# Waits at their instructions, and a pair's weights as two products in six buffers

## The chip, the cores and the metric

The kernel runs on one core of a Trainium2 chip. The metric is the time of one execution on the device, in microseconds (us). A core has five engines that run their own instruction streams and meet at semaphores: TensorE (PE; its weight loads are PEld in the rows), VectorE (DVE), ScalarE (ACT), GpSimd (POOL) and SyncE (SP). Sixteen DMA engines move data between HBM and on-chip memory; SP issues plain transfers here and POOL issues indirect ones.

## The reference

One layer of a hybrid model over 128 prompt tokens and 512 latent tokens, width 1024, all in float32. First a token mixer: adaLN-modulated RMSNorm, a bidirectional diagonal state-space scan over one half of the channels and a short convolution over the other, an output projection, a residual. Then the part in which this kernel spends most of its time, a retrieval of single-neuron experts:

```python
q = (xb @ w_query).reshape(TOKEN_BLOCK, PEER_HEADS, 2, PEER_DQ // 2)      # 128 tokens, 8 heads
s = jnp.einsum("thse,sne->thsn", q, sk)                                   # scores on 2 x 128 keys
s1, i1 = lax.top_k(s[:, :, 0], PEER_TOPK)                                 # 16 best of each half
s2, i2 = lax.top_k(s[:, :, 1], PEER_TOPK)
cand = s1[..., :, None] + s2[..., None, :]                                # 256 sums
top, pos = lax.top_k(cand, PEER_TOPK)
idx = ...                                                                 # i1 * 128 + i2 at pos
gate = jax.nn.softmax(top, axis=-1)
hid = jnp.einsum("thkd,td->thk", expert_u[idx], xb)
act = jax.nn.gelu(hid) * gate
out = jnp.einsum("thk,thkd->td", act, expert_v[idx])
```

The experts are 16384 rows of expert_u and of expert_v, each of 1024 floats. Residual and final RMSNorm follow.

## The kernel before

The mixer takes the first fifth of the run. The retrieval goes over 5 blocks of 128 tokens, 8 heads in each: 40 groups (G), and in each group k = 0 to 15, the 16 chosen experts of every token. The table holds a row of expert_u and a row of expert_v side by side, 8 KB together. One indirect transfer of 128 rows (1 MB) brings four experts of each of 32 tokens, so k and the 128 partitions of a transfer cover 128 tokens times 16; h2r has four tiles of the tokens, repeated to match.

For each G and k, in the order of the code:

- POOL (last loop, L1904 to L1915) issues the gather into the next slot of a ring: 8 slots, and 11 from number 100 on. Ahead of it stand the wait for topk_done (new indices, k = 0 alone), the wait for v_done (TensorE has used the slot's previous rows), and a no-op that may not be fused, which carries these waits (L1913).
- VectorE (dot, L1721) waits for the landing (row_in) and makes the dot product of the first half of each row with its token: one custom instruction of 1024 elements and one that reads the sum.
- ScalarE (gelu, L1276) takes the gelu of a pair of sums.
- VectorE (weigh, L1731) makes the pair's weights: gel times gate (L1737), then, behind a wait on that product (act_done) and one for v_done (the buffer of two pairs ago, L1739), the product of the 128 x 32 matrix fold with both values (L1740) into wgt, two buffers.
- TensorE (add_rows, L857) multiplies the second half of the rows with these weights, four products of 512 columns (L867), adds in PSUM, and raises v_done twice.

weigh for the pair k - 2, k - 1 stands behind dot(k) for even k. During group G VectorE also makes the top-k of group G + 1, in stages ahead of the dots of k = 0 to 5 and 8 (topk_stage L1715, experts_and_gates L1698, take_experts L1708). Chain (L79) is the helper that counts this engine's own instructions in a semaphore and waits for the count; with hold it puts a no-op that may not be fused behind the wait, which then carries it. TensorE turns the chosen indices and gates (spread_experts, L848), waiting for gi_ready.

Between these, in program order on each engine, stand the latent tokens' mixer (groups 0 to 7), their query projections (query_lat L825, 16 products of 512 columns in two halves, groups 7 to 14) and scores, and the output of finished blocks. TensorE, VectorE and ScalarE each work strictly in the order of their own stream. An instruction of the program carries one wait; a second wait stands as an instruction of its own.

cond (L212) holds the conditioning vectors; its last reader is the modulation product (L517), over at 152 us. dcol (L208) is read by L1186 at 103 us.

## Time and profile before

| | us |
|---|---|
| median of 3 runs | 1942.64 |
| lowest, highest | 1942.29, 1944.19 |
| profiled execution, its time | 1939.85 |
| profiled execution, its span from first to last instruction | 1938.1 |

| engine | busy us | share of the span |
|---|---|---|
| TensorE, products | 1196.4 | 62% |
| TensorE, weight loads | 473.1 | 24% |
| VectorE | 1418.3 | 73% |
| ScalarE | 373.2 | 19% |
| POOL | 720.4 | 37% |

The page moves 753 MB by DMA, 671 of them by POOL's gathers. Waits, no-ops and DMA-issuing instructions of SP are not counted in the page's numbers of instructions. A row of the timeline gives the start, the duration, the engine, the line, the operation and in brackets how long the engine sat idle before it and whom it waited for. The DMA share of a window is the mean busy share of the sixteen engines as their packets' times add up; packets of one engine overlap a little, so a full window reads 1.01.

### The profile page before, as it was taken

The page shows a single profiled execution, that of the slowest core. Times are in us where ns is not written, and L with a number is a line of the kernel's source. Part 1 is how long each engine was busy: PE and PEld are TensorE (multiplying, and loading weights), DVE is VectorE, ACT ScalarE, POOL GpSimd, SP SyncE. Part 2 cuts the span into 40 slices and gives each one's busy share as a digit, 9 for nine tenths or more (in the row PEclk, how much of TensorE's full clock was granted, in tenths as well). Part 3 has the DMA queues.
Part 4 walks back from the last instruction along what each step waited for, and adds up shares of the span by engine and source line. Part 5 has one row for each costly group of instructions (what it writes and reads, how often), then busy time and mean ns, then how long its engine had stood idle before and what let it go on. Part 6 is the DMA issues. An engine that isn't in the chain of part 4 may idle for free.

```text
span 1938.1 us, 22600 instructions
## 1 busy us (share of the span) xinstructions
PE 1196.4 (62%) x7716; PEld 473.1 (24%) x7716; DVE 1418.3 (73%) x3894; ACT 373.2 (19%) x845; POOL 720.4 (37%) x666
## 2 busy tenths in 40 slices
PE   6999898999767777774643434453444454444434
PEld 3569643444322322220210000111000010111001
DVE  8968567777766776668777777777777778877775
ACT  5142341221122111111210011121111011111010
POOL 0000233343533433335444444444444444344441
PEclk9999899999878877775655555565555565555555
DMA  9855699999999999999999999999999999999994
GB/s 373 328 200 199 277 391 400 374 414 417 385 421 378 409 421 417 396 397 401 421 421 423 421 421 421 421 421 420 420 418 413 420 410 400 421 419 417 414 416 192
DMA packets 120979, 753.25 MB, mean 389 GB/s; under 512 B 12240, under 2 KB 27856, under 8 KB 33568
## 3 DMA queue, kind: packets, MB, share of 16 engines
q0 software_dynamic: 92160, 671.13, 84.2%
q1 hardware_dynamic: 28704, 80.69, 11.0%
q8 instruction: 60, 0.98, 0.2%
q14 instruction: 55, 0.45, 0.1%
HBM read 749.12 MB, written 11.04 MB: 392 GB/s over the span
## 4 chain that ended last, share of the span: by engine, by line
DMA 31%; PE 30%; DVE 26%; issue 11%; ACT 2%; POOL 0%; SPq 0%; DVEq 0%; POOLq 0%; ACTq 0%
DMA r<-table,gidx 20%; DMA mix_r<-table,gidx 8%; DVE r L1728 8%; PE bank L867 7%; PE bank L835 6%; PE bank L972 3%; PE bank L985 2%; DMA r<-w_u 2%; DVE mix_r L1728 2%; DVE wgt L1740 1%; PE bank L802 1%; PE bank L565 1%; DVE r L1695 1%; DVE i L1669 1%; DVE r L1670 1%
## 5 line engine op out<-in xcount | busy, mean ns | idle before, releaser
L1914 POOL DMA_INDIRECT r<-table,gidx x542 | 604.6, 1115 | 887.8 <-PE bank L867 712.6
L867 PE MATMUL bank<-r,wgt 128*32 128x512 f32 x2168 | 494.0, 914 | 577.4 <-DVE wgt L1740 577.2
L1728 DVE CUSTOM_DVE_ANT_0 r<-r 128x1024 f32<-128x1024 f32 x542 | 659.2, 1224 | 212.8 <-DMA r<-table,gidx 198.8
L867 PEld LDWEIGHTS bank<-r,wgt 128*32 128x32 f32 x2168 | 56.4, 130 | 884.1 <-DVE wgt L1740 844.8
L1278 ACT ACTIVATE r<-r 128x2 f32<-128x2 f32 x320 | 65.1, 204 | 1016.0 <-DVE r L1728 1015.5
L867 PE MATMUL bank<-mix_r,wgt 128*32 128x512 f32 x392 | 131.2, 971 | 123.6 <-DVE wgt L1740 123.6
L1914 POOL DMA_INDIRECT mix_r<-table,gidx x98 | 107.8, 1100 | 138.3 <-PE bank L867 114.7
L1728 DVE CUSTOM_DVE_ANT_0 mix_r<-mix_r,r 128x1024 f32<-128x1024 f32 x98 | 119.6, 1224 | 41.5 <-DMA mix_r<-table,gidx 39.0
L1737 DVE TENSOR_TENSOR r<-r 128x2 f32<-128x2 f32 x320 | 50.3, 157 | 118.9 <-ACT r L1278 118.9
L835 PE MATMUL bank<-hT_r,r 128*128 128x512 f32 x256 | 120.8, 627 | 0.9 <-ACT hT_r L1132 0.9
L1740 DVE TENSOR_TENSOR wgt<-fold,r 128x64 f32<-128x64 f32 x320 | 72.0, 225 | 11.1
L835 PEld LDWEIGHTS bank<-hT_r,r 128*128 128x128 f32 x256 | 50.2, 201 | 75.8 <-issue 75.8
L1278 ACT ACT_TABLE_LOAD x51 | 65.4, 1283 | 0.9
L985 PE MATMUL bank<-mix_r,r 128*128 128x512 f32 x128 | 61.0, 619 | 0.0
L867 PEld LDWEIGHTS bank<-mix_r,wgt 128*32 128x32 f32 x392 | 14.2, 135 | 186.3 <-DVE wgt L1740 178.3
L972 PE MATMUL bank<-hT_r,r 128*128 128x512 f32 x128 | 59.1, 604 | 0.0
L853 PEld LDWEIGHTS bank<-r,ident 128*32 128x32 f32 x1280 | 43.1, 139 | 46.7 <-DVE r L1706 39.9
L1728 DVE DVE_READ_ACCUMULATOR2_ANT r<- 128x1 f32 x640 | 53.0, 83 | 0.0
L1274 ACT ACT_TABLE_LOAD x40 | 51.3, 1283 | 0.7
L892 PE MATMUL bank<-mix_r,modrow 128*128 128x512 f32 x80 | 46.9, 723 | 3.2 <-ACT r L1293 1.9
L853 PE MATMUL bank<-r,ident 128*32 128x8 f32 x1280 | 46.8, 195 | 1.5 <-DVE r L1706 1.5
L1668 DVE MAX8 r<-r 128x8 f32<-128x128 f32 x80 | 19.4, 284 | 23.4 <-ACT r L1270 15.9
(360 smaller groups left out, 1508.1 us busy)
## 6 DMA issues: line engine op xcount, KB each, us to landing
r<-w_mod SPq DMA_DIRECT2D x24, 1024.0 KB, 9.8
r<-wq_heads SPq DMA_DIRECT2D x14, 1024.0 KB, 8.0
r<-table,gidx POOLq DMA_INDIRECT x542, 17.5
wq_heads<-w_query SPq DMA_DIRECT2D x8, 1024.0 KB, 11.6
r<-w_tiles SPq DMA_DIRECT2D x12, 512.0 KB, 8.2
x_r<-w_tiles SPq DMA_DIRECT2D x10, 512.0 KB, 5.9
hT_r<-xT SPq DMA_DIRECT2D x4, 640.0 KB, 6.1
r<-w_u SPq DMA_DIRECT2D x1, 2048.0 KB, 30.4
```

The costliest lines, as they stand in the source:

```text
L835: last = mm(bank[2 + h][:, :], wqb[:, k, h * P:(h + 1) * P], hT[:, k, CTX:T], start=(k == 0), stop=(k == KD - 1))
L853: last = mm(bank[3][TG * s:TG * s + TG, 8 * tg:8 * tg + 8], ident[:, TG * tg:TG * tg + TG], gi[:, :, 4 * s:4 * s + 4], start=True, stop=True)
L867: last = mm(bank[ACC[b % 2][h]][to:to + TG, :], wgt[:, g % 2, e, :], rows[SLOT[G * TOPK + k]][:, D + h * 512:D + (h + 1) * 512], start=(G ...
L892: last = mm(bank[at[h]][:, :], modrow[:, tg // 2, tg % 2 * P:(tg % 2 + 1) * P], h2tok[:, 512 * h:512 * h + 512], start=True, stop=True)
L972: last = mm(bank[(4, 5, 7)[r]][:, :], wtl[(tile + 2) % 3][:, k, :], hT[:, k, CTX:T], start=(k == 0), stop=(k == KD - 1))
L985: last = mm(bank[OUT_BANK[m % 3]][:, :], woA[:, m % 4, k, :], mixl[:, k, :], start=(k == 0), stop=(k == KD - 1))
L1274: A(e16, top, ACT.Exp, bias=small[:, 0:1], accum_out=small[:, 1:2]).then_inc(exp_done, 1)
L1278: A(gel[:, par, 2 * g:2 * g + 2], hid[:, par, 2 * g:2 * g + 2], ACT.Gelu_apprx_tanh).then_inc(gelu_done, 1)
L1728: V.tensor_tensor_reduce(row, row, h2r[tg], 1.0, 0.0, ALU.mult, ALU.add, hid[:, par, k:k + 1]).then_inc(dot_done, 1)
L1737: wl(tt(a, a, gate[:, par, 2 * g:2 * g + 2], ALU.mult))
L1740: tt(wgt[:, g % 2, :, :], fold[:, :].rearrange("p (a m) -> p a m", a=1).broadcast_to([P, 2, TG]), a.rearrange("p (g m) -> p g m", m=1).bro ...
L1914: G_.indirect_dma_start(rows[SLOT[j]], None, table, bass.IndirectOffsetOnAxis(gidx[:, e, k:k + 1], 0)).then_inc(row_in[SLOT[j]], 16)
```

## The change

- On POOL the no-op ahead of each gather is gone: a wait stands at the gather itself.
- In the top-k chain on VectorE three no-ops of a group are gone (behind L1670, L1680 and L1683). Waits for the chain's own count at the end of a stage stand at the beginning of the next one, behind the dot between them; the wait for cand_ready moves from next_sums to match_places. The two instructions of L1694 are one, a product with the constants 128 and 1 that two memsets put into dcol ahead of the first chain. The wait for gi_mm ahead of L1703 is gone, and gi_ready is raised by L1703 and by L1706, so TensorE waits for twice the count.
- A pair's weights are two instructions, each the product of fold, gel (a scalar per partition) and gate, of 128 x 32, with no wait between them and none for v_done. They go by turns to six places: the two of wgt and four in cond.

```diff
--- before.py
+++ after.py
@@ -82,13 +82,17 @@
     def __init__(self, eng, sem, base=0):
         self.eng, self.sem, self.n, self.base = eng, sem, 0, base
 
-    def __call__(self, *instructions, hold=False):
+    def __call__(self, *instructions, hold=False, wait=True):
         for ins in instructions:
             self.n += 1
             ins.then_inc(self.sem, 1)
-        self.eng.wait_ge(self.sem, self.n + self.base)
+        if wait:
+            self.wait()
         if hold:
             self.eng.nop(nofuse=True)
+
+    def wait(self):
+        self.eng.wait_ge(self.sem, self.n + self.base)
 
 
 def build(nc, xT, condT, cols, w_mod, w_u, w_tiles, w_o, ssm, bc, dskip, skT, w_query, table, y_out, st_out, kfull):
@@ -231,6 +235,12 @@
         pos = sb("pos", [P, TOPK], U32)
         ab = sb("ab", [P, TOPK, 2], U32)
         gidx = sb("gidx", [P, 2, TOPK], U32)
+
+        late_weights = cond[:, :, :].rearrange("p (s e) m -> p s e m", e=2)
+
+        def pair_weights(n):
+
+            return wgt[:, n % 6] if n % 6 < 2 else late_weights[:, n % 6 - 2]
 
         def col(a, n=1):
             return colv[:, a:a + n]
@@ -344,7 +354,6 @@
         h2c_ready = sem("h2c_ready")
         dot_done = sem("dot_done")
         gelu_done = sem("gelu_done")
-        act_done = sem("act_done")
         wgt_ready = sem("wgt_ready")
         v_done = sem("v_done")
         peer_ev = sem("peer_ev")
@@ -847,7 +856,7 @@
 
             def spread_experts(t):
 
-                pe.wait_ge(gi_ready, t + 1)
+                pe.wait_ge(gi_ready, 2 * (t + 1))
                 for s in range(4):
                     for tg in range(NTG):
                         last = mm(bank[3][TG * s:TG * s + TG, 8 * tg:8 * tg + 8], ident[:, TG * tg:TG * tg + TG], gi[:, :, 4 * s:4 * s + 4],
@@ -864,7 +873,7 @@
                     for e in range(2):
                         k = 2 * g + e
                         to = TG * ((k + 2 * h) % NTG)
-                        last = mm(bank[ACC[b % 2][h]][to:to + TG, :], wgt[:, g % 2, e, :], rows[SLOT[G * TOPK + k]][:, D + h * 512:D + (h + 1) * 512],
+                        last = mm(bank[ACC[b % 2][h]][to:to + TG, :], pair_weights(NPR * G + g)[:, e, :], rows[SLOT[G * TOPK + k]][:, D + h * 512:D + (h + 1) * 512],
                                   start=(G % HEADS == 0 and k < NTG), stop=(G % HEADS == HEADS - 1 and k >= TOPK - NTG))
                         if h:
                             last.then_inc(v_done, 1)
@@ -1656,7 +1665,7 @@
             for k in range(KS, KD):
                 last = ts(hT[:, k, 0:CTX], hT[:, k, 0:CTX], gs[:, k, 0:1], modT[:, 3 * KD + k, 0:1], ALU.mult, ALU.add)
             last.then_inc(xsc_ready, 1)
-            NT = 25
+            NT = 23
 
             def best_keys(cl, t):
 
@@ -1667,40 +1676,42 @@
                 src = sc if t < NQC else scst[:, h8, b - 2, :].rearrange("p (h n) -> p h n", h=2)
                 cl(*[V.max(m16[:, h, 0:8], src[:, h, :]) for h in range(2)], hold=True)
                 cl(*[V.max_index(i16[:, h, 0:8], m16[:, h, 0:8], src[:, h, :]) for h in range(2)],
-                   *[V.match_replace(sc2[:, h, :], m16[:, h, 0:8], src[:, h, :], NEG) for h in range(2)], hold=True)
+                   *[V.match_replace(sc2[:, h, :], m16[:, h, 0:8], src[:, h, :], NEG) for h in range(2)], wait=False)
 
             def next_keys(cl, t):
 
+                cl.wait()
                 cl(*[V.max(m16[:, h, 8:16], sc2[:, h, :]) for h in range(2)], hold=True)
-                cl(*[V.max_index(i16[:, h, 8:16], m16[:, h, 8:16], sc2[:, h, :]) for h in range(2)])
+                cl(*[V.max_index(i16[:, h, 8:16], m16[:, h, 8:16], sc2[:, h, :]) for h in range(2)], wait=False)
 
             def best_sums(cl, t):
 
                 c2 = cand.rearrange("p (a b) -> p a b", a=TOPK)
+                cl.wait()
                 cl(tt(c2, m16[:, 0, :].rearrange("p (a b) -> p a b", b=1).broadcast_to([P, TOPK, TOPK]),
-                      m16[:, 1, :].rearrange("p (a b) -> p a b", a=1).broadcast_to([P, TOPK, TOPK]), ALU.add), hold=True)
+                      m16[:, 1, :].rearrange("p (a b) -> p a b", a=1).broadcast_to([P, TOPK, TOPK]), ALU.add))
                 cl(V.max(top[:, 0:8], cand), hold=True)
-                cl(V.max_index(pos[:, 0:8], top[:, 0:8], cand), V.match_replace(cand2, top[:, 0:8], cand, NEG), hold=True)
+                cl(V.max_index(pos[:, 0:8], top[:, 0:8], cand), V.match_replace(cand2, top[:, 0:8], cand, NEG), wait=False)
 
             def next_sums(cl, t):
 
+                cl.wait()
                 cl(V.max(top[:, 8:16], cand2), ts(small[:, 0:1], top[:, 0:1], -1.0, None, ALU.mult), hold=True)
                 V.max_index(pos[:, 8:16], top[:, 8:16], cand2).then_inc(cand_ready, 1)
+
+            def match_places(cl, t):
+
                 dve.wait_ge(cand_ready, t + 1)
-
-            def match_places(cl, t):
-
                 cl(ts(ab[:, :, 0], pos[:, :], 4, None, ALU.logical_shift_right), ts(ab[:, :, 1], pos[:, :], 15, None, ALU.bitwise_and),
-                   ts(i12[:, 0, :], i16[:, 0, :], float(NKEY), None, ALU.mult), V.tensor_copy(i12[:, 1, :], i16[:, 1, :]))
+                   tt(i12, i16[:, :, :], key_step, ALU.mult))
                 cl(tt(e4, ab[:, :, :].rearrange("p k (h j) -> p k h j", j=1).broadcast_to([P, TOPK, 2, TOPK]),
-                      iota[:, :].rearrange("p (k h j) -> p k h j", k=1, h=1).broadcast_to([P, TOPK, 2, TOPK]), ALU.is_equal))
+                      iota[:, :].rearrange("p (k h j) -> p k h j", k=1, h=1).broadcast_to([P, TOPK, 2, TOPK]), ALU.is_equal), wait=False)
 
             def experts_and_gates(cl, t, par):
 
+                cl.wait()
                 cl(tt(e4, e4, i12.rearrange("p (k h) j -> p k h j", k=1).broadcast_to([P, TOPK, 2, TOPK]), ALU.mult))
-                if t:
-                    dve.wait_ge(gi_mm, t)
-                cl(V.tensor_reduce(gi[:, 1, :], eq.rearrange("p (k x) -> p k x", k=TOPK), AX.X, ALU.add))
+                V.tensor_reduce(gi[:, 1, :], eq.rearrange("p (k x) -> p k x", k=TOPK), AX.X, ALU.add).then_inc(gi_ready, 1)
                 dve.wait_ge(exp_done, t + 1)
                 cl(V.reciprocal(small[:, 3:4], small[:, 1:2]))
                 ts(gi[:, 0, :], e16, small[:, 3:4], None, ALU.mult).then_inc(gi_ready, 1)
@@ -1717,6 +1728,7 @@
                 (best_keys, next_keys, best_sums, next_sums, match_places)[n](cl, t)
 
             e4 = eq.rearrange("p (k h j) -> p k h j", k=TOPK, h=2)
+            key_step = dcol[:, 0:2].rearrange("p (h j) -> p h j", j=1).broadcast_to([P, 2, TOPK])
 
             def dot(G, par, k):
 
@@ -1731,14 +1743,11 @@
             def weigh(G, par, g):
 
                 n = NPR * G + g
-                wl = Chain(dve, act_done, n)
                 dve.wait_ge(gelu_done, n + 1)
-                a = gel[:, par, 2 * g:2 * g + 2]
-                wl(tt(a, a, gate[:, par, 2 * g:2 * g + 2], ALU.mult))
-                if n >= 2:
-                    dve.wait_ge(v_done, 2 * (n - 1))
-                tt(wgt[:, g % 2, :, :], fold[:, :].rearrange("p (a m) -> p a m", a=1).broadcast_to([P, 2, TG]),
-                   a.rearrange("p (g m) -> p g m", m=1).broadcast_to([P, 2, TG]), ALU.mult).then_inc(wgt_ready, 1)
+                for e in range(2):
+                    k = 2 * g + e
+                    last = stt(pair_weights(n)[:, e, :], fold[:, :], gel[:, par, k:k + 1], gate[:, par, k:k + 1].broadcast_to([P, TG]), ALU.mult, ALU.mult)
+                last.then_inc(wgt_ready, 1)
 
             pk = peer.rearrange("p (k t) -> p k t", k=KD)
             nf = colv[:, COL_NF:COL_NF + KD].rearrange("p (k a) -> p k a", a=1).broadcast_to([P, KD, P])
@@ -1816,15 +1825,17 @@
                        ALU.mult).then_inc(xsl_ready, 1)
 
             cl = Chain(dve, topk_seq)
+            dve.wait_ge(dm_ready, 1)
+            cl(V.memset(dcol[:, 0:1], float(NKEY)), V.memset(dcol[:, 1:2], 1.0), wait=False)
             for n in range(5):
                 topk_stage(cl, 0, 0, n)
             experts_and_gates(cl, 0, 0)
             take_experts(cl, 0, 0)
-            assert cl.n == NT, cl.n
+            assert cl.n == NT + 2, cl.n
             for G in range(NALL):
                 b, head = G // HEADS, G % HEADS
                 e, t = G % 2, G + 1
-                cl = Chain(dve, topk_seq, t * NT)
+                cl = Chain(dve, topk_seq, t * NT + 2)
                 k0 = 0 if G else 2
                 for k in range(TOPK):
                     if t < NALL:
@@ -1910,7 +1921,6 @@
                         pool.wait_ge(v_done, PREV[j] + 1)
                     elif SLOT[j] >= SLOTS:
                         pool.wait_ge(zol_mm, KD)
-                    pool.nop(nofuse=True)
                     G_.indirect_dma_start(rows[SLOT[j]], None, table,
                                           bass.IndirectOffsetOnAxis(gidx[:, e, k:k + 1], 0)).then_inc(row_in[SLOT[j]], 16)
     return nc
```

## Rows read from the trace of the kernel before

**Rows 1.** The page of the kernel before: busy time, DMA queues

```profile
PE 1196.4 (62%) x7716; PEld 473.1 (24%) x7716; DVE 1418.3 (73%) x3894; ACT 373.2 (19%) x845; POOL 720.4 (37%) x666
...
q0 software_dynamic: 92160, 671.13, 84.2%
...
q8 instruction: 60, 0.98, 0.2%
q14 instruction: 55, 0.45, 0.1%
```

**Rows 2.** Windows: busy PE, PEld, DVE, ACT, POOL; clock, DMA share, GB/s

```profile
300.00:420.00 120.00, 109.01 (x552) 51.09 (x550) 83.00 (x217) 24.09 (x50) 43.30 (x40) 1.00 0.98 391
...
800.00:900.00 100.00, 70.94 (x352) 23.82 (x344) 69.97 (x197) 14.02 (x38) 40.98 (x37) 0.70 0.97 394
...
960.00:1200.00 240.00, 102.94 (x600) 21.42 (x592) 181.58 (x508) 29.66 (x73) 106.67 (x94) 0.51 1.01 421
...
1911.00:1920.00 9.00, 3.15 (x16) 0.20 (x8) 5.45 (x12) 0.41 (x2) 0.00 (x0) 0.50 0.06 26
```

**Rows 3.** The list of waits: engine, line <- whom; us, times, longest

```profile
POOL r L1914 <- PE bank L867: 712.6, 239, 10.0
...
ACT r L1263 <- PE bank L835: 125.9, 16, 9.1
```

**Rows 4.** Timeline of the tail: start, us, engine, line, operation [idle before]

```profile
1903.06 0.94 POOL L1914 DMA_INDIRECT r<-table,gidx  x1 [2.31 <-PE bank L867]
...
1920.97 1.23 DVE L1728 CUSTOM_DVE_ANT_0 r<-r 128x1024 f32<-128x1024 f32 x1 [0.89 <-DMA r<-table,gidx]
...
1922.47 0.16 DVE L1737 TENSOR_TENSOR r<-r 128x2 f32<-128x2 f32 x1 [0.27 <-ACT r L1278]
1922.67 0.23 DVE L1740 TENSOR_TENSOR wgt<-fold,r 128x64 f32<-128x64 f32 x1
```

**Rows 5.** Timeline of VectorE alone in the steady part: the dots

```profile
1135.20 1.23 DVE L1728 CUSTOM_DVE_ANT_0 r<-r 128x1024 f32<-128x1024 f32 x1 [1.25 <-DMA r<-table,gidx]
...
1137.69 1.23 DVE L1728 CUSTOM_DVE_ANT_0 r<-r 128x1024 f32<-128x1024 f32 x1 [0.92 <-DMA r<-table,gidx]
...
1141.14 1.23 DVE L1728 CUSTOM_DVE_ANT_0 mix_r<-mix_r,r 128x1024 f32<-128x1024 f32 x1 [2.21 <-DMA mix_r<-table,gidx]
```

**Rows 6.** Timeline around a query projection, POOL and TensorE

```profile
736.53 1.06 PE L867 MATMUL bank<-r,wgt 128*32 128x512 f32 x8
...
738.39 1.34 POOL L1914 DMA_INDIRECT r<-table,gidx  x1 [5.48 <-PE bank L867]
...
740.03 0.94 POOL L1914 DMA_INDIRECT r<-table,gidx  x1 [0.30 <-issue]
```

**Rows 7.** DMA queues between 1138.9 and 1139.4 us

```profile
q14 instruction: 1, 0.01, 4.2%
```

**Rows 8.** DMA queues between 967 and 1921 us

```profile
q14 instruction: 27, 0.22, 0.1%
```

**Rows 9.** Groups of VectorE by line: count, busy us, mean ns, idle before

```profile
L1740 DVE TENSOR_TENSOR wgt<-fold,r 128x64 f32<-128x64 f32 x320 | 72.0, 225 | 11.1
...
L1737 DVE TENSOR_TENSOR r<-r 128x2 f32<-128x2 f32 x320 | 50.3, 157 | 118.9 <-ACT r L1278 118.9
...
L1706 DVE TENSOR_SCALAR r<-r,small 128x16 f32<-128x16 f32 x40 | 9.4, 234 | 1.4
```

**Rows 10.** Timeline of the first top-k chain and the first gather

```profile
202.92 0.49 DVE L1668 MAX8 r<-r 128x8 f32<-128x128 f32 x2 [4.50 <-ACT r L1259]
...
206.01 0.43 DVE L1680 TENSOR_TENSOR r<-r 128x256 f32<-128x256 f32 x1
...
206.54 0.43 DVE L1682 MAX8 r<-r 128x8 f32<-128x256 f32 x1
...
209.17 0.25 DVE L1693 TENSOR_SCALAR ab<-pos 128x16 uint32<-128x16 uint32 x2
...
214.83 1.12 POOL L1914 DMA_INDIRECT r<-table,gidx  x1 [49.38 <-DVE gidx L1713]
```

## The prediction

> **What bounds the kernel now.** I read the page first, then the windows by stage, then who waits for whom, then the timeline at four places. The run has two halves. Up to about 217 us the DMA queues are used in bursts and TensorE's chain leads. From there to 1921 us the kernel gathers 640 blocks of 128 expert rows, 1 MB each, and these are 84% of all DMA time [rows 1]. In that half the DMA share of a window is never under 0.97 before 1905 us, and TensorE, VectorE and ScalarE all have room [rows 2]. POOL waits 713 us for the slots that L867 frees [rows 3], but that wait costs nothing while gathers stand in the queue: one issued at 1903.06 us is the last, and its dot starts only at 1920.97, 18 us later, with seven others in front of it [rows 4]. So the floor is 640 blocks at 2.49 us, the distance of two dots in the steady part (1135.20 to 1137.69 [rows 5]).
>
> Two things stand on that floor. First, the transfers run dry for short moments before 960 us. A full window reads 1.01; 300 to 420 us reads 0.98 and 800 to 900 reads 0.97 [rows 2]. (1.01 - 0.98) x 120 + 0.04 x 100 is 7.6 us, and the other six windows up to 960 us lie within 0.02 of full and add about 4: some 12 us of idle transfer. Its cause is that TensorE works strictly in order: a query projection of some 8 us (L835; 125.9 / 16) stands in front of the next L867, and ScalarE waits for that projection ahead of its gelus, 16 times [rows 3, 6]. Second, the sixteen DMA engines are not equal at the end. From 1911 to 1920 us the share is 0.06 and the rate 26 GB/s, which is one engine of sixteen (421 / 16 = 26) [rows 2]: fifteen have finished and one is about 9 us behind. A gather has landed only when all sixteen have, so that one engine sets the second half.
>
> Why is it behind? The dots of the steady part start 2.49 us apart, and once in a while 3.45 us (1137.69 to 1141.14, where VectorE waits 2.21 us for the landing and not 1.25 or 0.92) [rows 5]. At that place the DMA view has one packet of the instruction queue q14 [rows 7]. 
>
> **The change, part by part.** Everything is counted against the profiled execution: its span is 1938.1 us and its time 1939.85; the median of the runs is 1942.64, 2.8 above it. I take the differences over to the median unchanged.
>
> *Fewer instructions to fetch.* On VectorE a head loses: the separate wait for v_done in each of 8 weights (8), three no-ops in the top-k chain (3), the second wait in front of three dots (3), the second waits at L1702 and L1704 (2), and one of the two instructions of L1694 (1). That is 17 of 105, 88 left. Of the 19 steps 19 x 88 / 105 = 15.9 stay: 3.1 x 0.95 = 2.9 us off the second half. In the 17 heads before 960 us two more fetches go, but there the engine that falls behind is caught up with whenever the queue runs dry, so I take half of 2 x 0.95: 1.0 us (bounds 0 and 2). POOL loses its no-op in front of each gather, 594 in all, so its fetches halve; q14 has 27 packets in this stretch [rows 8], 19 of them VectorE's, and I see no wide step at the other eight, so that is worth nothing. The q14 total should fall from 55 packets to about 45.
>
> The Trainium skill speaks against this part: its page "Runtime: NRT & Kernel Launch", section "Instruction fetch mechanics", says that the sequencer fetches ahead over its own DMA queue and that crossing a block costs one tail bump, mostly hidden. For VectorE the trace agrees, which never stalls on it; what is not hidden is the time on a DMA engine that is full. By the page this part would be 0 and not 3.9 us.
>
> *Shorter way from landing to free slot.* Now two instructions make a pair's weights: L1737 (157 ns) and L1740 (225 ns) [rows 9]; in the tail the first starts at 1922.47 and the second ends at 1922.90 [rows 4], 0.43 us. The new ones are two products of 128 x 32 with a per-partition scalar and don't depend on each other. The trace has none of that shape: the nearest from below is L1737's 157 ns, from above L1706's 234 ns, which has a scalar read per partition [rows 9]; the second can start 0.08 us after the first (the pair of L1693, 0.25 us for two of 0.17 [rows 10]) or, at worst, when the first ends. So 0.24 to 0.47 us; I take 0.35, nearer to the overlapped end because independent instructions of this chain do overlap: 0.08 us saved (bounds -0.04 and 0.19). POOL's no-op is priced by VectorE's: behind an instruction of the held kind the next starts 0.10 us after its end (206.44 to 206.54), behind a plain wait 0.035 us (L1740's idle, 11.1 / 320) [rows 9, 10], so 0.06 us; it can be zero, and up to 0.3, the gap between two gathers of which the second waits for nothing (0.30 in the row of 740.03 [rows 6]), if the no-op makes all of it. This matters only where the transfers run dry: 16 times behind L835 and, by the same reading, some 6 times before 540 us, 22 in all. After a projection the first gather follows TensorE (736.53 + 1.06 to 738.39 [rows 6]) and gains POOL's share alone. I take 22 x 0.06 + 8 x 0.08 = 2.0 us (bounds: -0.4 and 8). Elsewhere it only makes a gather wait longer in the queue.
>
> *The wait for v_done in front of the weights goes, and six buffers come.* Worth nothing: no row has VectorE waiting for TensorE there; L1740's idle time is 11.1 us over 320 and has no releaser [rows 9]. Nothing new is late behind it, since PE takes the weights in the same order.
>
> *The head of the chain.* The first top-k stands wholly on the path to the first gather. It loses three held no-ops (3 x 0.06) and one short instruction (0.08): 0.3 us. The two new memsets and the wait for dm_ready lie in the 4.50 us in which VectorE waits for the first scores [rows 10]; were that cover gone they would cost some 0.2 us. Later top-k chains lose the same but are not on the path; for them gi_ready comes in two steps, and the second, which TensorE needs, is where it was. Moving the waits for topk_seq and cand_ready behind a dot puts nothing new in front of anyone: what they guard is read only in the next stage.
>
> *The tail.* The last pair's weights are on the path: 0.1 us.
>
> Sum: 2.9 + 1.0 + 2.0 + 0.3 + 0.1 = 6.3 us, so 1939.85 becomes about 1933.6, and the median 1936.4.
>
> On the no-ops the Trainium skill has a second rule, "VectorE: DVE Perf Modes", section "The DRAIN you can't avoid": a semaphore after each operation costs nothing extra. By it the 0.3 us at the head would be 0.1. The rows disagree for the held kind, where a no-op carries the wait.
>
> **The rivals.**
> *The stream is all there is (1941 to 1942.5).* If the wide steps come with the fetch but not from VectorE's, or the freed time is eaten by the other fifteen engines, and the dry moments are TensorE's alone, then 0.3 + 0.1 + 22 x 0.02 = 0.8 us stay: 1941.8. For it: the share is 1.01 for half the run [rows 2]. Against it: the share of 0.06 in the last 9 us, which says that fifteen engines have 9 us to spare. The Trainium skill's "Runtime: NRT & Kernel Launch", as told above, comes out here too.
> *The gather is dearer with its wait on itself (1949).* The place is POOL's gather in the dry moments. If the chip starts preparing a gather only when the wait on it is over, where a no-op in front let it be ready, each such gather comes later. With 0.5 us (the difference between POOL's 0.8 us from TensorE's end and the 0.3 us between two gathers) it is 22 x 0.5 = 11 us, less 3.9 for the fetches and 0.4: 1942.64 + 6.7 = 1949. It would show as slower by 0.2% from (3.9 + 4.3) / 22 = 0.37 us on. Nothing in the trace excludes it: no gather there carries its own wait.
> *The dry moments close further (1929).* If the no-op makes the whole 0.30 us between gathers, 22 x 0.3 + 8 x 0.19 = 8.1 us in place of 2.0: 1930.3; with the fetches' upper bound 1929.3.
> *The change doesn't do what it says:* the wait might still stand as an instruction of its own before each gather. Then POOL's share is 0 and the sum 5.0: 1937.6, within the forecast's own range.
>
> **How the numbers follow.** Forecast 0.56, its own range 1932 to 1939.5 (the bounds of the first two parts); the stream alone 0.24; dearer gathers 0.11; dry moments closed 0.09. A measurement of this kernel can tell about 0.2%, 3.9 us, from no change. Faster by more than that is below 1938.8: nearly all of the forecast (0.49) and 0.09, so 0.58. Slower by more is above 1946.5: 0.08. The rest is 0.34. The range reaches from 1930, which takes in most of the closing case, to 1944, which takes in the stream alone and the mild half of the dearer gathers.
>
> **What would show it.** In the changed kernel's profile: q14 at about 45 packets; wide steps of the dots 58 us apart and not 49, 16 of them after 967 us; the stretch from 967 us to the last landing 3 us shorter for the same gathers; the share of 0.06 at the end lasting some 6 us and not 9; the share of 800 to 900 us up from 0.97 only by a few thousandths; the first gather issued 0.3 us earlier, at about 214.5. The distance from TensorE's end to POOL's gather (now 0.8 us) decides between the forecast and the dearer gathers. I am wrong if the second half is as long as before while VectorE's fetches are fewer, or if the dry moments grow.

## The result and the profile after

The kernel after takes 1924.35 us (median of 6 runs, 1921.9 to 1928.34) beside 1943.41 us for the kernel before in the same session: a ratio of 0.9913, 95% interval 0.9897 to 0.9929. The gain is 17 us by the ratio and 19 by the medians. The prediction was 6.3 us, and its range ended at 1930. The direction was right, the size was wrong by a factor of about three.

The page of the kernel after, the lines that answer to [rows 1] and the new weights:

```profile
span 1926.5 us, 21346 instructions
...
PE 1192.1 (62%) x7716; PEld 472.7 (25%) x7716; DVE 1405.5 (73%) x3856; ACT 373.3 (19%) x845; POOL 782.5 (41%) x666
...
q8 instruction: 60, 0.98, 0.2%
q14 instruction: 46, 0.38, 0.0%
...
L1749 DVE SCALAR_TENSOR_TENSOR cond<-fold,r 128x32 f32<-128x32 f32 x424 | 87.4, 247 | 75.0 <-ACT r L1287 75.0
```

The instruction queue q14 fell from 55 packets to 46 (45 were expected). A pair's weights, two products of 247 ns that overlap, take 0.41 us where the old two instructions took 0.43 [rows 4]; 0.35 was expected.

The windows of after that answer to [rows 2], with the same columns, the tail's taken over the last stretch in which one DMA engine works alone:

```profile
300.00:420.00 120.00, 110.12 (x561) 51.33 (x559) 83.60 (x220) 24.23 (x50) 43.89 (x40) 1.00 1.00 401
800.00:900.00 100.00, 69.99 (x316) 23.27 (x312) 68.37 (x197) 13.81 (x37) 47.96 (x41) 0.70 0.99 400
960.00:1200.00 240.00, 99.29 (x588) 19.72 (x592) 181.35 (x508) 31.25 (x75) 116.03 (x95) 0.51 1.01 422
...
1898.00:1909.00 11.00, 4.38 (x20) 0.60 (x24) 6.19 (x16) 0.41 (x2) 0.00 (x0) 0.50 0.06 26
```

Both windows that were short of transfers are fuller: 0.98 became 1.00 and 0.97 became 0.99. The prediction let the second rise by a few thousandths only. The steady part (422 GB/s, was 421) had nothing to gain per block. At the end one engine is 11 us behind (it was about 10 in the kernel before), where 6 were expected.

POOL's gather behind TensorE in the steady part of after (start, us, engine, line, operation, idle before):

```profile
1499.26 1.06 PE L876 MATMUL bank<-r,cond 128*32 128x512 f32 x1
...
1500.63 0.94 POOL L1924 DMA_INDIRECT r<-table,gidx  x1 [1.80 <-PE bank L876]
```

From TensorE's end (1499.26 + 1.06) to the gather it is 0.31 us now and was 0.80 [rows 6]. So the no-op had cost 0.49 us, not 0.06, each time. The first gather shows it too: it is issued 11.27 us after the first top-k starts and was 11.91 us after it. That it comes at 215.16 us and not at 214.5, as forecast, is because the first top-k itself started 1 us later in this execution.

Where the gain lies, by two marks that every trace has: the start of the first top-k chain, and the start of the chain of group 17 (about 940 us, where the dry half ends).

| profiled execution | first chain to chain 17 | chain 17 to the end |
|---|---|---|
| before | 742.2 | 993.0 |
| before without POOL's no-op | 741.2 | 993.2 |
| before with the new weights | 741.4 | 991.8 |
| after | 733.1 | 989.5 |
| after with the no-op back | 730.3 | 989.1 |
| before with the new top-k chain | 730.7 | 990.2 |

The mean of three old chains is 741.6 and 992.7, that of three new ones 731.4 and 989.6: 10.2 us come from the dry half and 3.1 from the second, where the prediction had 3.3 (1.0, 2.0 and the head's 0.3) and 3.0. These are 13.3 of the 17 us. The profiled executions of the three old kernels lie 0.4 to 3.6 us under their medians, that of after 3.9 above its own, so the rest can't be placed.

### The profile page after: what moved, and what is told of

Its sections match the earlier page's. It is cut to its first block, busy times and chain, and to the rows that moved or that the text cites. A ratio compares the mean times of both kernels' runs of the same rounds, so it can differ in the third digit from the quotient of the medians.

```text
span 1926.5 us, 21346 instructions
## 1 busy us (share of the span) xinstructions
PE 1192.1 (62%) x7716; PEld 472.7 (25%) x7716; DVE 1405.5 (73%) x3856; ACT 373.3 (19%) x845; POOL 782.5 (41%) x666
## 4 chain that ended last, share of the span: by engine, by line
DMA 40%; PE 32%; DVE 23%; issue 2%; ACT 1%; POOL 1%; SPq 0%; DVEq 0%; POOLq 0%; ACTq 0%
DMA r<-table,gidx 28%; DVE r L1740 9%; DMA mix_r<-table,gidx 9%; PE bank L876 7%; PE bank L844 6%; PE bank L981 3%; PE bank L994 2%; DVE mix_r L1740 2%; DMA r<-w_u 2%; DVE cond L1749 1%; PE bank L811 1%; POOL r L1924 1%; DMA r<-w_mod 1%; PE bank L673 1%; DVE i L1678 1%
## 5 line engine op out<-in xcount | busy, mean ns | idle before, releaser
L1924 POOL DMA_INDIRECT r<-table,gidx x542 | 653.5, 1206 | 823.0 <-PE bank L876 682.3
L876 PE MATMUL bank<-r,cond 128*32 128x512 f32 x1432 | 328.0, 912 | 376.4 <-DVE cond L1749 376.1
L876 PE MATMUL bank<-r,wgt 128*32 128x512 f32 x736 | 167.3, 923 | 191.6 <-DVE wgt L1749 191.6
L876 PEld LDWEIGHTS bank<-r,cond 128*32 128x32 f32 x1432 | 37.3, 130 | 577.9 <-DVE cond L1749 555.1
L1924 POOL DMA_INDIRECT mix_r<-table,gidx x98 | 120.5, 1229 | 127.6 <-PE bank L876 108.8
L876 PE MATMUL bank<-mix_r,cond 128*32 128x512 f32 x264 | 91.3, 991 | 86.0 <-DVE cond L1749 86.0
L1749 DVE SCALAR_TENSOR_TENSOR cond<-fold,r 128x32 f32<-128x32 f32 x424 | 87.4, 247 | 75.0 <-ACT r L1287 75.0
L876 PEld LDWEIGHTS bank<-r,wgt 128*32 128x32 f32 x736 | 18.9, 130 | 294.4 <-DVE wgt L1749 278.3
L1749 DVE SCALAR_TENSOR_TENSOR wgt<-fold,r 128x32 f32<-128x32 f32 x216 | 44.5, 248 | 42.9 <-ACT r L1287 42.8
L876 PE MATMUL bank<-mix_r,wgt 128*32 128x512 f32 x128 | 40.8, 953 | 38.0 <-DVE wgt L1749 38.0
```

The costliest lines, as they stand in the source:

```text
L876: last = mm(bank[ACC[b % 2][h]][to:to + TG, :], pair_weights(NPR * G + g)[:, e, :], rows[SLOT[G * TOPK + k]][:, D + h * 512:D + (h + 1) * ...
L1749: last = stt(pair_weights(n)[:, e, :], fold[:, :], gel[:, par, k:k + 1], gate[:, par, k:k + 1].broadcast_to([P, TG]), ALU.mult, ALU.mult)
L1924: G_.indirect_dma_start(rows[SLOT[j]], None, table, bass.IndirectOffsetOnAxis(gidx[:, e, k:k + 1], 0)).then_inc(row_in[SLOT[j]], 16)
```

## Experiments: which part of the change

The first pair takes one part each way: the kernel before without POOL's no-op (e1), and the kernel after with it (e2).

```diff
-                    pool.nop(nofuse=True)                # e1, on before
+                    pool.nop(nofuse=True)                # e2, on after
                     G_.indirect_dma_start(rows[SLOT[j]], None, table,
```

> The kernel before with one edit: the no-op ahead of each gather is gone. Theory A (the no-op lies between a slot's release and the gather and is dear wherever the transfers have run dry): TensorE's end to POOL's gather falls from 0.80 to 0.31 us; some 22 dry moments x 0.49 = 11 us less, all of it before 960 us, about 1932; the stretch from the 265th landing to the last stays at 953.8 us. Theory B (the no-op is worth VectorE's 0.06 us and the gain came from VectorE's chain and weights): 1.3 us less, about 1942.

Measured: 1941.26 beside 1941.73, ratio 0.9997 (0.9986 to 1.0008).

> The changed kernel with the no-op ahead of each gather put back; VectorE's edits stay. Theory A: 11 us of the gain are lost, 4 to 6 us below the kernel before stay (about 1938), of them 3.7 in the second half by fewer instruction fetches. Theory B: at most 1.3 us are lost, about 1926.

Measured: 1925.82, ratio 0.9917 (0.99 to 0.9935), within its spread the kernel after.

The 0.49 us between TensorE and a gather is real: from the first top-k to the first gather it is 11.27 us in the first of the two and 11.90 in the second. In time it can't be told from nothing, in either direction (the first run's interval is 1.6 us slower to 2.7 us faster). So the 11 us that 22 dry moments of 0.49 us would give are excluded, and the rival of the dearer gather with them. A term as small as the 1.3 us in my sum is not.

The other two parts alone, on the kernel before: the weights (e3; `weigh`, `pair_weights` and L867 as in the diff), and the top-k chain (e4; `Chain`, the stages, gi_ready and key_step as in the diff).

> The kernel before with only the weights changed (two fused products, six places, no wait for v_done). Theory A: 8 instructions of 105 fewer to fetch per head, 1.4 us in the second half and some tenths in the first: about 1941.5; the time from the pair's gelu to its weights stays at 0.41 to 0.43 us. Rival C (the missing wait for v_done and six buffers let weights be made ahead while TensorE does a projection, and the dry moments shrink): 5 us less or more, before 960 us.

Measured: 1938.37, ratio 0.9988 (0.9977 to 0.9999): 2.3 us (0.2 to 4.5).

> The kernel before with only VectorE's top-k chain changed. Theory A: 9 instructions of 105 fewer to fetch per head, 1.5 us in the second half, 0.3 us at the head of the chain, some tenths between: about 1941. Rival D (a shorter top-k lets the dots of the dry half come earlier): 4 us less or more, before 960 us.

Measured: 1925.35, ratio 0.9914 (0.9895 to 0.9934): the whole gain within the interval. It comes from the part for which the prediction had 0.3 us at the head and a share of the fetches.

Next, the new chain in one half only (both with everything else of after; the lines that choose are shown):

```diff
+            def new(t):
+                return t <= 16        # f1;  t > 16 in f2
```

> The changed kernel, but with the top-k chain of before (no-ops, waits in front of the dots, two instructions for i12) from group 17 on; the new chain only in groups 0 to 16, the half in which the transfers run dry. Theory E (VectorE is the bound while it makes six dots and the top-k stages between them: 17.1 us for six transfers of 2.49; the deferred waits and missing no-ops take 1.15 us off that per head, slots come free earlier in front of a projection, and dry moments shrink): most of the gain is here, 8 to 10 us below the kernel before of some 1941.5, about 1932; the stretch from the 265th landing to the last is that of the kernel with only the weights changed, 952.8 us. Rival F (the gain is spread over all heads): half of it, about 1933 with the second half at 945 to 948 us. Rival G (it is in the instruction fetches of the second half): 1939.

Measured: 1927.8, ratio 0.9922 (0.9907 to 0.9938).

> The mirror image: the new chain only from group 17 on, the chain of before in groups 0 to 16. Theory E: only the fetches gain, 3 to 4 us in the second half (950 us from the 265th landing to the last), about 1938; up to the 265th landing as before. Rival G: 1926.

Measured: 1938.23, ratio 0.9979 (0.9966 to 0.9991).

The new chain up to group 16 is enough for 15 us by the ratio, all other parts being there; the new chain behind it leaves 4. But VectorE has room in that half: it is busy 83.0 us of 120 in the first window of [rows 2]. So the question became why a shorter chain matters there.

## Experiments: the fetches

The first test is of the part of the prediction that I trusted. 48 dead no-ops a group, in groups 16 to 39, stand late in the group where the engine has time; once on VectorE and once on ScalarE:

```diff
+                if n >= 16 * NPR and g in (3, 4, 5, 6):              # h1, in weigh
+                    for _ in range(12):
+                        dve.wait_ge(gelu_done, n + 1)
+                        dve.nop(nofuse=True)
+                if G >= 16 and g in (3, 4, 5, 6):                    # h2, in gelu
+                    for _ in range(12):
+                        act.wait_ge(dot_done, G * TOPK + 2 * g + 2)
+                        act.nop(nofuse=True)
```

> The changed kernel with 48 idle no-ops per group on VectorE in groups 16 to 39, twelve behind each of four weights late in the group where VectorE has slack. Theory J (VectorE's instruction fetches cost the last DMA engine 0.95 us each): 24 x 48 / 128 = 9 fetches more, 8.6 us more, all behind the 265th landing (950 becomes 959 us), the wide steps of the landings some 38 us apart, about 1933. Rival K (fetches are hidden; VectorE's time is slack there): 1924 to 1926.

Measured: 1933.98, ratio 0.9946 (0.9933 to 0.996).

> The changed kernel with the same 48 no-ops per group on ScalarE. The same nine fetches more in the count of q14, but ScalarE's fetches don't fall on the engine that is last. Theory J: within 1.5 us of the changed kernel, about 1925. If any instruction fetch costs the time, whoever's it is, 8 us more, about 1933.

Measured: 1925.36, ratio 0.9904 (0.9889 to 0.9919).

The DMA queues between 967 and 1911 us, first of after, then of each of the two, have for q14:

```profile
q14 instruction: 21, 0.17, 0.0%
```

```profile
q14 instruction: 30, 0.25, 0.1%
```

```profile
q14 instruction: 30, 0.25, 0.1%
```

Both fetch nine packets more; only VectorE's cost time: against the kernel after 9.6 us by the medians and 6.4 by the ratios, against its twin in the same session 8.6 and 8.2, and 9.4 from chain 17 to the end in the profiled executions (998.9 and 989.5). The landings of the first have 24 steps that are wider by 0.8 to 1.2 us, one per 39 us, and two by 0.7; those of the second have 16, one per 58 us, like after. In sum the wide steps are 24.5 us over the usual 2.49 in the first and 15.7 in the second. So each fetch of VectorE costs the gathers about 0.95 us. That it falls on the one DMA engine that is last, and those of ScalarE (and, by the pair e1 and e2, of POOL) on engines with time to spare, is inferred from these times; the traces don't name the engine of a packet. The Trainium skill says in "Runtime: NRT & Kernel Launch", section "Instruction fetch mechanics", that this is mostly hidden. For ScalarE that agrees; for VectorE nine fetches cost 6 to 10 us, and the measurement decides. The lag at the end doesn't count the fetches, as the prediction took it to. The first of the two runs has nine more and ends like the kernel after, with one engine alone for about 11 us:

```profile
1905.00:1915.00 10.00, 3.43 (x16) 0.20 (x8) 5.24 (x11) 0.41 (x2) 0.00 (x0) 0.50 0.06 25
```

## Experiments: work at one place or another of VectorE's order

If 1.1 us less on VectorE is worth something in the dry half, then 1.2 us more should cost something, and where it costs shows the path. An idle reduction of 1,024 elements goes into each group, ahead of one dot:

```diff
+                    if k == 3 and G <= 15:       # f4: k == 13;  m1: k == 8 and 6 <= G <= 13;  m2: k == 9, same groups
+                        V.tensor_reduce(spare[:, :], ident[:, :].rearrange("p (a t) -> p a t", a=1).broadcast_to([P, 8, P]), AX.X, ALU.add)
                     dot(G, e, k)
```

> The changed kernel with one idle reduction of 1024 elements (about 1.2 us, its result is not used) on VectorE ahead of the dot of k = 3 in groups 0 to 15, amid the top-k stages. Theory E: it takes back what the new chain gave in the dry half, 6 to 9 us above the changed kernel, about 1932. Rival H (what counts is the form of the chain, where waits stand, not VectorE's time): at most 2 us above it.

Measured: 1933.15, ratio 0.9954 (0.994 to 0.9968).

> The same reduction ahead of the dot of k = 13 in the same groups, where VectorE makes only dots and weights. Theory E: VectorE has slack there and the time stays within 2 us of the changed kernel, about 1925. If VectorE's whole time counted (not only that stretch), it would be as much as at k = 3.

Measured: 1922.08, ratio 0.9892 (0.9875 to 0.9909).

The same work costs 9 us at place 3 and nothing at place 13 (11 us apart in the same session). A backlog of VectorE would make both cost alike. The chain of waits says what is special about place 3. First the kernel before over one group of the projections (start, us, what; the sum of these pieces is the path):

```profile
785.16 0.50 DVE r L1668 x2
...
797.93 1.11 issue
...
806.55 0.24 DVE wgt L1740
806.83 1.93 PE bank L867 x8
808.76 8.40 PE bank L835 x16
817.16 1.00 PE bank L867 x8
818.16 7.06 PE bank L835 x16
825.22 1.00 PE bank L867 x8
826.22 2.00 PE bank L844 x16
828.24 0.60 ACT r L1267
...
829.49 0.50 DVE r L1668 x2
```

It is a ring. VectorE starts the top-k of the next group at 785.16 and makes dots and stages by turns until the weights of pair 3 (places 6 and 7) at 806.8: 21.7 us. TensorE can't start the projection sooner, since that stands behind this pair in its order; with the projection, three pairs and the scores it takes until 828.2: 21.4 us. ScalarE copies the scores, and VectorE begins the next top-k at 829.49: 1.3 us. No transfer is in it. One turn is 44.3 us, and a group with its transfers takes 40.8 us in the second half, so here the ring is what sets the time, and the DMA engines run dry while it turns. The same of the kernel after:

```profile
777.86 0.50 DVE r L1677 x2
...
798.00 0.34 DVE cond L1749 x2
798.39 1.93 PE bank L876 x8
800.32 9.08 PE bank L844 x16
...
818.46 2.00 PE bank L853 x16
820.48 0.60 ACT r L1276
...
821.72 0.50 DVE r L1677 x2
```

VectorE's part is 20.5 us, 1.1 less. There is not one "issue" piece in this turn, where before has five of 0.8 to 1.1 us. They aren't idle time: VectorE has a dot under way in each, as at 797.93 in the timeline of before:

```profile
797.89 1.22 DVE L1728 CUSTOM_DVE_ANT_0 r<-r 128x1024 f32<-128x1024 f32 x1
```

The 1.1 us come in small pieces, from the first instruction of a stage to the next dot: 0.12 to 0.13 in each of the three stages in which waits were only moved or dropped, 0.18 in the one that also lost an instruction, 0.23 and 0.29 in the two that also lost no-ops. VectorE alone in the same turn of after shows why place 13 is free:

```profile
810.16 0.41 DVE L1749 SCALAR_TENSOR_TENSOR cond<-fold,r 128x32 f32<-128x32 f32 x2 [6.87 <-ACT r L1287]
...
818.22 0.42 DVE L1749 SCALAR_TENSOR_TENSOR wgt<-fold,r 128x32 f32<-128x32 f32 x2 [5.36 <-ACT r L1287]
...
821.72 0.49 DVE L1677 MAX8 r<-r 128x8 f32<-128x128 f32 x2 [1.95 <-ACT r L1279]
```

From its weights at 798.4 to the next top-k VectorE is idle for 14 of 23 us: ScalarE takes the projection's result ahead of the gelu that VectorE waits for.

In VectorE's order its edge lies between place 8, just ahead of pair 3's weights, and place 9, just behind them. One dot apart, and in the eight groups of the projections only (they are 6 to 13, not 7 to 14 as the description of the kernel before has it):

> The kernel after, with one idle reduction of 1,024 elements (about 1.2 us) on VectorE ahead of the dot of place 8 in groups 6 to 13, the eight groups in which TensorE projects latent queries. Theory L, a handoff in a ring: TensorE's 22 us with the projection and VectorE's 20.5 us from the top-k stages to the weights of the pair with places 6 and 7 follow each other with no overlap, and set the head's period. Place 8 stands ahead of those weights in VectorE's order, so the reduction lies on the ring: 8 x 1.2 = 9.6 us at most, and 4 to 9 us more than the kernel after (1924.4), so 1929 to 1934. Theory E, VectorE's backlog alone: the reduction costs the same here and one place later, some 2 to 5 us in both.

Measured: 1934.1 (6 runs), ratio 0.9962 (0.9948 to 0.9975).

> The same reduction in the same groups, ahead of the dot of place 9, which is the first instruction of VectorE behind those weights. Theory L: it lies in the 6.9 us for which VectorE waits for TensorE's first projection, and costs nothing: 1923 to 1926, and at least 4 us under its twin at place 8. Theory E: the same time as its twin within 1.5 us.

Measured: 1924.59, ratio 0.9911 (0.9898 to 0.9925).

9.5 us apart, where the ring says 9.6 at most and the backlog 1.5. In the traces it is the same: from the chain of group 7 to that of group 16 they take 395.5 and 386.3 us. The window from 540 to 960 us, first with the work at place 8, then at place 9 (busy PE, PEld, DVE, ACT, POOL; clock, DMA share, GB/s):

```profile
540.00:960.00 420.00, 292.61 (x1398) 105.09 (x1396) 296.34 (x834) 77.91 (x186) 183.61 (x156) 0.74 0.99 403
```

```profile
540.00:960.00 420.00, 296.28 (x1423) 105.94 (x1422) 302.78 (x848) 78.12 (x187) 194.31 (x160) 0.75 1.00 413
```

The transfers run at 403 GB/s with the work on the ring and at 413 just off it. Before and after have 406 and 411 there.

## Experiments: a shorter ring, or slots that come free sooner

Two runs give slots back sooner and leave the ring nearly as long as it is: the projection in four pieces at pairs 3 to 6, with ScalarE's copies at 4 and 6, and each top-k stage behind the dot and the weights and not ahead of them.

```diff
-                        if g in (4, 5):
-                            query_lat(u, g - 4)
+                        if 3 <= g < 7:                 # g1: half of a half each
+                            query_lat(u, g - 3)
-                        topk_stage(cl, t, 1 - e, k - k0)
                     dot(G, e, k)
+                        topk_stage(cl, t, 1 - e, k - k0)      # g2, behind weigh
```

> The changed kernel with each latent query projection of 8 products cut into two pieces of four, one ahead of each of four pairs (g = 3 to 6), and not two whole ones ahead of two pairs; ScalarE takes the results behind the pairs g = 4 and 6. The dry moments of 540 to 960 us hold 4.7 us of idle transfer in the changed kernel. If TensorE's block of 7 to 8 us makes them, they fall to 2 us or less and the time by 2 to 4 us, about 1921; if the total of TensorE's work between two scores makes them, no change or a loss of up to 3 us, because the scores come no earlier.

Measured: 1925.78, ratio 0.9906 (0.9891 to 0.9921).

> The changed kernel with each top-k stage behind the dot and the weights of its k and not ahead of them. Theory E (in the dry half the slots come free late because VectorE is behind with six dots): the weights of three pairs per head come 1 to 3 us earlier, the dry moments shrink further, 3 to 6 us less, about 1920. Against it: the indices of the next head come one dot later, which delays POOL's first gather of a head where it waits for them.

Measured: 1926.18, ratio 0.9906 (0.9891 to 0.9921).

From a landing to the slot's next gather it took 17.5 us on the mean in after (gathers 120 to 264), and 16.3 and 16.1 in these two; the time didn't move. How soon a slot comes free isn't the limit by itself.

The ring can also be shortened with VectorE's work untouched, by moving the projection one pair earlier in TensorE's and ScalarE's order (on after, then on before):

```diff
-                        if g in (4, 5):
-                            query_lat(u, g - 4)
-                        if g == 6:
+                        g0 = 4 if u == HEADS else 3
+                        if g in (g0, g0 + 1):
+                            query_lat(u, g - g0)
+                        if g == g0 + 2:
                             scores_lat(u)
```

> The kernel after, with the latent projection and its scores one pair earlier in TensorE's order (pairs 3, 4 and 5 instead of 4, 5 and 6), for seven of the eight heads; no instruction is added or removed. Theory L: the ring gets shorter by one pair's part of VectorE (2.9 us in the trace of after), and what there is to win is the transfer time still idle from 540 to 960, 4.7 us: 1919.5 to 1922.5. Theory E: VectorE has the same work in the same order, so 1924.4, within 1.5 us.

Measured: 1924.94, ratio 0.991 (0.9896 to 0.9924).

> The kernel before with that move alone. Theory L: VectorE's chain needn't be touched; the ring of 44.3 us gets 3 us shorter, and of the 7.0 us of idle transfer from 540 to 960 some 4 to 6 come back: 1935.5 to 1938 beside a before of 1941 to 1943. Theory E: no change, within 1.5 us.

Measured: 1939.05 (12 runs beside 17 of before), ratio 0.9985 (0.9976 to 0.9993).

On after the expectation failed. The ring did get shorter, from 43.4, 43.9 and 44.3 us for three groups in a row to 41.6, 41.3 and 41.3. But where a block of tokens is finished the early projection met the closing work, and that one head took 47.6 us, not 41.9. On before the gain is 3 us by the ratio (1.4 to 4.7), under the 4 to 6 expected; its profiled execution has a head of 47.2 us too, and doesn't show the gain at all. The last two, both on after, were to leave that head alone, and move by one pair and by two:

```diff
-                        g0 = 4 if u == HEADS else 3
+                        g0 = 4 if u in (HEADS, HEADS + 2) else 3      # n1;  else 2 in n2
```

> The kernel after, the projection one pair earlier in six heads: as the run before it, but the head of group 8 is left as it was, since there the early projection met the block's closing work (its top-k to top-k time was 47.6 us, against 41.9 in after, while five others fell by 1 to 3 us each). Theory L with the ring still the limit in the dry half: that 5.7 us comes back as far as transfers were idle, so 1919.5 to 1922.5. Theory F, a floor: the ring of after is within a few us of what the transfers need, and what is gained in one head is waited for in the next; then 1923.5 to 1926 again.

Measured: 1923.93, ratio 0.9916 (0.9902 to 0.9929).

> The same with the projection two pairs earlier. The ring would be some 7 us shorter than in after, 37 us a head, well under the second half's 40.5 us of transfers a head. Theory L: 1919 to 1922.5, no better than one pair earlier by more than 1 us. Theory F: 1923 to 1926, or later, since the scalar engine now stands behind the projection ahead of the activations of pairs 3 and 4, and VectorE behind it.

Measured: 1926.7, ratio 0.9932 (0.9918 to 0.9945).

The chain of waits of the first of them, summed by line over 795 to 880 us:

```profile
by line: PE bank L844 31.5%; DMA r<-table,gidx 17.5%; DVE r L1742 17.4%; PE bank L876 9.3%; PE bank L853 4.7%; DVE mix_r L1742 4.0%; DVE cond L1751 2.7%; issue 2.0%; DVE r L1709 1.6%; DVE r L1716 1.6%; DVE i L1687 1.5%; DVE i L1680 1.4%; DV
```

I had the wrong head: the group that closes a block beside the projection is 9, not 8, and its head is still 46.2 us here. So this pair doesn't tell a floor from that head's loss. What the traces do say is that less is left. Now the transfers themselves stand in that chain with 17.5%, where after has none between 755 and 850 us. The stretch from 540 to 960 us runs at 416 GB/s, and the time in which DMA engines have no packet there is 2.4 us of sixteen, beside 4.7 in after and 7.0 in before. How much a perfect ring could still give is not fixed by that: 4.7 us by the idle time of after, 10 by its rate (411 beside 421 GB/s over 420 us). No run here got either: the profiled execution of this one is 1921.08, but its median is within 0.5 us that of after. Two pairs early it is 3 us slower by the ratios; ScalarE then holds back the gelus of pairs that VectorE needs on the ring, which is argued and not shown. No version beats the kernel after by a measurable amount.

## Why the prediction was wrong

- *Fewer instructions to fetch, 2.9 us in the second half.* Right in mechanism and size. The marks give 3.1; h1 and h2 show what a fetch costs; 16 wide steps after 967 us, 58 us apart, as forecast (16 and 58). One consequence is wrong: the last engine's lag should have fallen from 9 to 6 us and is 11. It is about 11 in the run with nine fetches more as well, so it doesn't measure them. That the other fifteen can run ahead only by the few gathers that stand in the queue would fit, and is not shown.
- *First half, 1.0 us for fetches.* Not separated by any run.
- *Landing to free slot, 2.0 us.* Wrong in both its terms. POOL's no-op was mis-sized (0.49 us, not 0.06: I priced it by VectorE's) and what it gives can't be told from 0 (e1, e2), since the ring has no POOL in it. The weights save 0.02 us and not 0.08; they are on the ring and in the fetches, and gave 2.3 us alone (e3), of which one end of the interval is 0.2.
- *The wait for v_done and the six buffers, nothing.* No run speaks against it: the weights part as a whole is those 2.3 us, and it drops 8 instructions of 17 that a head no longer fetches.
- *The head of the chain, 0.3 us.* Wrong, the shorter chain gave nothing here. The first chain took 9.24 us (203.90 to 213.14) after 9.29. In after VectorE idles 0.46 us ahead of L1700, and so it does in every run with this chain; in before it is 0.10 us there. Both kernels have a wait with a held no-op at this place, and why it became longer stays open. What the head did gain is 0.64 us by POOL's no-op ahead of the first gather, for which the sum had no term.
- *"Later top-k chains lose the same but are not on the path."* This is the step that failed, twice. They don't lose the same: between two dots, a deferred wait is over by the time the dot has run. From dot to dot with a stage between, the six stages took 17.14 us in before and 16.00 in after in most groups of the second half, 1.14 less, where three held no-ops at 0.06 and one short instruction made 0.26. And they are on the path in the dry half. I had seen TensorE's strict order and the projection of 8 us [rows 3, 6], and read it as TensorE holding back slots. I hadn't followed the chain of waits backwards from the projection: it begins when VectorE has made pair 3's weights, and these come 21.7 us after it has taken up the previous scores.
- *The size of the dry half.* I priced the idle transfer at 12 us and then let only 2 of it go. The eight groups of the projections should give 8 x 1.1 = 9 us by the ring. From the chain of group 7 to that of group 16 it is 392.8 us in before and 388.0 in after, but single executions differ: the four traces with the old chain there (before, e1, e3, f2) have 393.5 on the mean, the six with the new one (after, e2, e4, f1, h1, h2) 387.3, which is 6.2 us less. Most of the remainder lies between the chains of group 2 and group 7, where TensorE is busy 0.92 of the time with the latent mixer (110.12 of 120 us in the first window of after): 237.4 to 238.0 us in those four traces, 233.8 to 233.9 in those six, 3.7 less. It is 237.7 in f3 with the reduction at place 3, so VectorE's chain is on the path there as well. The chain of waits of before has the same ring there, without a transfer in it:

```profile
419.19 0.46 PE bank L822 x4
419.67 0.39 ACT r L1259
...
421.75 0.41 DVE r L1668 x2
...
436.51 0.23 DVE wgt L1740
...
436.79 1.06 PE bank L867 x8
...
464.22 0.57 PE bank L822 x4
```

VectorE works for 17 us from the scores to a pair's weights, and TensorE for 27 us from these to the next scores. No run puts work just ahead of and just behind these weights, so where this ring's edge lies is not shown. The f3 run as a whole lost no more (8.8 us) than the reduction at place 8 in the eight groups of the projection alone (9.7), so its cost doesn't simply add up over the groups.

Part of the gain was given back by TensorE, and the windows show where. The two stretches of TensorE's part in the turn shown above, up to the change of clock and behind it, first of before, then of after (columns as in the windows above; the clock is the third number from the end):

```profile
808.80:811.40 2.60, 2.60 (x3) 1.07 (x4) 2.56 (x7) 0.00 (x0) 2.23 (x2) 0.50 1.03 425
811.40:828.30 16.90, 16.90 (x66) 7.58 (x68) 4.49 (x12) 1.44 (x5) 4.50 (x4) 1.00 0.96 375
```

```profile
800.30:804.30 4.00, 4.00 (x9) 1.81 (x6) 2.98 (x8) 0.00 (x0) 2.02 (x2) 0.50 1.01 422
804.30:820.50 16.20, 16.20 (x64) 7.17 (x66) 4.26 (x10) 1.40 (x5) 4.53 (x3) 1.00 1.01 401
```

TensorE has been waiting by turns for VectorE's weights when the projection starts, and its granted clock is 0.50 of full, 1.2 GHz. It rises to 2.4 GHz 2.6 us into the projection in before and 4.0 us in after, so the first projection takes 9.08 us and not 8.40. VectorE's 1.1 us less a turn came out as 0.5 us: 43.86 us from top-k to top-k, not 44.33. Over four turns in a row, of which this is the third, after has 42.70, 43.37, 43.86 and 44.28 us where before has 44.57, 44.30, 44.33 and 44.35: in the last of them hardly anything of it is left. The same rows show what the ring did to the transfers: 0.96 and 375 GB/s in before's projection, 1.01 and 401 in after's.

The rivals are all excluded: the stream alone by the measured 17 us, the dearer gathers and the dry moments closing by POOL's 0.30 us by e1 and e2. The dry moments did close, but for another reason than the rival's.

## What to carry to other kernels

When an engine has room on average, ask for every stretch whether its work overlaps with anything at all: follow the chain of waits through one whole period, and if it comes back to the same instruction without a transfer in it, everything in that ring counts in full, however low the engines' busy shares are. To test it, put the same idle work just ahead of the instruction that hands over and just behind it. And place a wait behind independent work, not in front of it: in the turn shown three stages got 0.12 to 0.13 us shorter by their waits alone. For six stages that is some 0.7 of the 1.1 us, an estimate, and more than the no-ops themselves.

## What the hardware showed that I hadn't expected

- A no-op that carries POOL's wait costs 0.49 us ahead of a gather (0.80 to 0.31 us from TensorE's end), eight times VectorE's 0.06.
- A fetch of 128 instructions of VectorE costs 0.95 us where the transfers are the limit; nine fetches of ScalarE more cost nothing (1925.36 us beside 1933.98). Whose fetches they are matters more than how many there are.
- Behind a wait on another engine's old signal VectorE starts its next instruction 0.08 us before the last one is over in the profile (a dot at 795.35 behind weights that run from 795.00 to 795.43), where behind a held no-op it started 0.10 us after the end (206.44 to 206.54 [rows 10]).
